# Hybrid GLA and block-sparse attention layer on eight cores: score and mask in one 128-row matmul, with copies, additions and weight loads moved

**Profiler page.** One profiled execution on the slowest core, in us unless ns is written; L12 is line 12 of the kernel. 1 busy time (PEld: TensorE's weight loads), 2 busy tenths in 40 slices (PEclk: granted clock), 3 DMA queues, 4 the chain that ended last, 5 costly groups with the idle time before them and its releaser, 6 DMA issues.

```text
span 3918.5 us, 65030 instructions; the slowest of 8 cores (3899.6 to 3918.5 us)
## 1 busy us (share of the span) xinstructions
PE 3606.1 (92%) x18893; PEld 1572.1 (40%) x19254; DVE 2028.8 (52%) x4197; ACT 1908.8 (49%) x3858; POOL 26.2 (1%) x51
## 2 busy tenths in 40 slices
PE   6759899989999999999999999999999999998978
PEld 2324344433444444433344444343344444443333
DVE  2345364464656555464465656465365647456342
ACT  2345446455544536545453545645544554645531
POOL 1000000000000000000000000000000000000000
PEclk8869999999999999999999999999999999999989
DMA  9979843422434342342435343342344434342233
GB/s 230 216 166 170 184 162 105 175 98 108 162 140 170 130 175 98 130 151 108 151 119 203 110 152 139 121 169 78 119 162 153 160 140 162 116 165 97 87 132 137
DMA packets 97263, 562.99 MB, mean 144 GB/s; under 512 B 11823, under 2 KB 13183, under 8 KB 45220
## 3 DMA queue, kind: packets, MB, share of 16 engines
q1 hardware_dynamic: 87316, 529.63, 38.8%
q0 software_dynamic: 9616, 29.18, 5.4%
HBM read 544.96 MB, written 61.87 MB: 155 GB/s over the span
## 4 chain that ended last, share of the span: by engine, by line
PE 75%; DVE 10%; issue 6%; DMA 4%; ACT 4%; DVEq 0%; ACTq 0%; SPq 0%
PE ps L880 29%; PE ps L916 21%; PE ps L1041 7%; PE ps L1020 4%; PE ps L887 3%; PE ps L1029 2%; DVE s_rp L1409 2%; PE ps L906 1%; PE ps L867 1%; DVE s_x L1415 1%; DMA s_x<-w_ada 1%; DMA s_wslot<-wb 1%; DVE s_t L1428 1%; PE ps L840 1%; DMA s_wslot<-wb_in 1%
## 5 line engine op out<-in xcount | busy, mean ns | idle before, releaser
L880 PE MATMUL ps<-s_hT,s_wslot 128*128 128x512 bf16 x5473 | 1287.7, 383 | 46.6 <-DMA s_wslot<-wb 15.8
L1232 ACT ACTIVATE s_Pt<-ps,s_nbias 128x512 bf16<-128x512 f32 (+3 forms) x1280 | 728.7, 621 | 666.9 <-PE ps L1029 357.7
L916 PE MATMUL ps<-s_wslot,s_arena 128*128 128x512 bf16 x4017 | 924.5, 379 | 20.6 <-DMA s_wslot<-wb 16.4
L880 PEld LDWEIGHTS ps<-s_hT,s_wslot 128*128 128x128 bf16 x5632 | 539.8, 99 | 664.8 <-issue 77.2
L916 PEld LDWEIGHTS ps<-s_wslot,s_arena 128*128 128x128 bf16 x4096 | 398.0, 98 | 476.0 <-issue 18.5
L1526 DVE TENSOR_TENSOR s_arena<-s_arena 128x512 bf16<-128x512 bf16 x512 | 217.8, 425 | 636.2 <-ACT s_arena L1247 628.6
L1247 ACT ACTIVATE s_arena<-ps 128x512 bf16<-128x512 f32 x448 | 266.5, 595 | 399.8 <-PE ps L880 399.4
L1041 PE MATMUL ps<-s_Pt,s_Vint 128*128 128x512 bf16 (+3 forms) x1217 | 335.6, 352 | 30.9 <-issue 10.5
L887 PE MATMUL ps<-s_wslot,s_hT 128*128 128x512 bf16 x1507 | 342.2, 382 | 23.1 <-DMA s_wslot<-wb_in 11.5
L1499 DVE TENSOR_TENSOR s_Pt<-s_Pt,s_Mown 128x256 bf16<-128x256 bf16 (+1 forms) x512 | 126.7, 255 | 290.9 <-ACT s_Pt L1232 277.2
L1020 PE MATMUL ps<-s_Qt,s_Kt 64*128 64x512 bf16 (+3 forms) x1280 | 245.0, 356 | 29.1 <-ACT s_Pt L1232 24.2
(11 more groups left out here) (175 smaller groups left out, 3006.8 us busy)
## 6 DMA issues: line engine op xcount, KB each, us to landing
s_wslot<-wb SPq DMA_DIRECT2D x256, 1024.0 KB, 4.9
s_wslot<-wb_in SPq DMA_DIRECT2D x93, 1024.0 KB, 5.5
s_R<-x SPq DMA_DIRECT2D x128, 512.0 KB, 8.5
s_wslot<-wb_out SPq DMA_DIRECT2D x32, 1024.0 KB, 8.7
out<-s_x SPq DMA_DIRECT2D x60, 512.0 KB, 6.3
wb<-w_ff POOLq DMA_DIRECT2D x16, 1024.0 KB, 36.7
s_arena<-w_ada SPq DMA_DIRECT2D x4, 2048.0 KB, 21.2
s_x<-w_ada SPq DMA_DIRECT2D x8, 1024.0 KB, 12.4
```

The source lines that it names most:

```text
L880: mm = e.matmul(ps[k][:, :], lhsT=wv(sl)[:, kc, c0:c0 + 128], rhs=hT[w][:, kc, :], start=(kc == 0), stop=(kc == 7))
L916: mm = e.matmul(ps[k][:, :], lhsT=uT[:, fc, tt * 128:(tt + 1) * 128], rhs=wv(sl)[:, fl, :], start=(fc == 0), stop=(fc == 31), skip_group_c ...
L1232: e.activation(out=Pt[:, (2 * st + par) % NPT, lo:TB], in_=ps[k][:, lo:TB], func=AF.Exp, bias=nbias[:, h:h + 1], scale=1.0).then_inc(free[ ...
```

**Starting point.**

- median of 3 executions: 3921.98 us (3918.1 to 4012.21)
- the profiled execution: 3920.25 us; span of the core shown 3918.5 us
- spans of the 8 cores: 3899.6 to 3918.5 us
- mean granted TensorE clock: 0.969 to 0.972
- TensorE matmul busy: 3606.1 us (92%)
- VectorE busy: 2028.8 us (52%)
- ScalarE busy: 1908.8 us (49%)
- GpSimd busy: 26.2 us (1%)
- chain that ended last: PE 75%, DVE 10%, issue 6%, DMA 4%, ACT 4%

**Computes.**

```python
def reference(x, c, ...):                      # BATCH 32, SEQ 2048, D_MODEL 1024, D_FF 4096
    shift_a, scale_a, gate_a, shift_m, scale_m, gate_m = split(silu(c) @ w_ada + b_ada, 6)
    h = rmsnorm(x, g_mix) * (1 + scale_a) + shift_a
    gq, gk, gv, gr, gg, mq, mk, mv = split(h @ w_in)
    log_a = log_sigmoid(gg @ w_gla_gate + b_gla_gate) / 16
    o_gla = gla_mixer(gq, gk, gv, log_a)       # 4 heads, dk 64, dv 128, chunks of 64, running state
    o_gla = rmsnorm(o_gla, g_gla_out) * silu(gr)
    o_moba = moba_mixer(mq, mk, mv, rel_bias)  # 8 heads of 64: own block of 256 keys, causal, and the
                                               # 3 earlier blocks with the largest q . mean(k); softmax
    y = concat([o_gla, o_moba]) @ w_out
    x = x + gate_a * y
    h = rmsnorm(x, g_mlp) * (1 + scale_m) + shift_m
    x = x + gate_m * (square(relu(h @ w_ff1)) @ w_ff2)
    return rmsnorm(x, g_final)
```

**Modification.** It has several parts.
- Keys with one-hot rows of their block in the other 64 rows are staged, for blocks with T of 2 or 3, in two tiles that lie in the residual tile R (rows 0 and 1 of it); GpSimd issues the copies, two for each pair of heads and each 512 keys. The queries lie in two tiles Qa, one for each head of a pair, whose other 64 rows hold that head's mask (T of 2 or 3) or zeros. A score is now one 128-row matmul for each head in every block, and the mask matmuls are gone.
- The x of the next block goes for two of its four row tiles into hT[0], not into R.
- GpSimd does the addition of the output projection to x, the two subtractions of the gate sums (from block 1 on), and the multiplication with g_gla_out, which is applied to the transposed GLA rows and no longer to the gate rows.
- The GLA's inter-chunk query is one tile of 128 rows, and the state Sb has a zeroed half for each head.
- From block 2 on, a weight load is issued at the place in the list where its slot is last used.
- rp, the gated product, has two buffers.

```diff
+            if n == 2:
+                self.steady = len(self.items)
             self.front(n)
             self.ticks(n)
         for tt in range(NT):
             self.items.append(("fin", self.nb - 1, tt))
         for tt in range(NT):
             self.items.append(("so", self.nb - 1, tt))
+
+    def sync_items(self):
+
+        order = []
+        for i, it in enumerate(self.items):
+            place = i
+            if it[0] == "w" and i >= self.steady:
+                place = min(i, max(self.steady, self.used_at[it[1], it[2] - 1]))
+            order.append((place, i))
+        return [self.items[i] for _, i in sorted(order)]
...
-                    if ch == 0 and tt in (1, 3) and here:
-                        add(("gz2" if tt == 1 else "gz3", n))
+                    if ch == 0 and tt == 1 and here:
+                        add(("gz2", n))
...
+            for c in range(T + 1 if here else 0):
+                self.stage(n, 0, c)
...
+    def stage(self, g, pr, c):
+        if g % self.nblk >= 2:
+            self.items.append(("ks", g, pr, c))
...
-                add(("sc", g, st, pr, 2 * j + c, lo, j if mask and j < i1 else None, fix, self.nfix))
+                add(("sc", g, st, pr, 2 * j + c, lo, fix, self.nfix))
+                if pr < 3 and ti % 4 == 3:
+                    self.stage(g, pr + 1, ti // 4)
...
-    Qt = sb("Qt", (128, 4, TB), BF16)
+    Qa = [sb("Qa%d" % i, (128, 4, TB), BF16) for i in range(2)]
...
+    hx = h0.bitcast(F32).rearrange("p (t d) -> p t d", d=D)
+    kst = [R[:, i, :].bitcast(BF16) for i in range(2)]
+    Sbh = Sb[:].rearrange("p (b a) n -> p b a n", a=2)
...
+        def scale_gla(e, c):
+            csl = slice(c % NT * 128, (c % NT + 1) * 128)
+            freed(e, ("btr", c))
+            e.wait_ge(bcast_in, 48)
+            e.tensor_tensor(out=attnT[:, 0:4, csl], in0=attnT[:, 0:4, csl], in1=A(goutT, 0, [[4, 128], [1, 4], [0, 128]]), op=ALU.mult).then_inc(go_s, 1)
+
+        def add_residual(e, g, i):
+            ch, tt = i // 4, i % 4
+            freed(e, ("op", g, i))
+            if ch == 0:
+                e.wait_ge(x_in[tt], x_res_count(g))
+                if g and g < nb - 1:
+                    e.wait_ge(x_out[tt], 16 * g)
+            e.tensor_tensor(out=xsum(g)[:, tt, ch * 512:(ch + 1) * 512], in0=R[:, tt, ch * 512:(ch + 1) * 512], in1=rp[i % 2][:], op=ALU.add).then_inc(x1_done, 1)
+
+        def gate_differences(e, g):
+            e.wait_ge(cum_s, 4 * g + 2)
+            for o, last in ((gsp, 63), (eC, 127)):
+                e.tensor_tensor(out=o.rearrange("p (c t) -> p c t", t=128), in0=cum.rearrange("p (c t) -> p c t", t=128),
+                                in1=A(arena, 3072 + last, [[8192, 128], [128, 8], [0, 128]]), op=ALU.subtract).then_inc(cum_s, 1)
...
-            for it in plan.items:
+            for it in plan.sync_items():
...
                     if m and tt == 0:
+                        ready(e, ("qk", m - 1, 3))
+                    elif m and tt == 2:
                         gla_read(e, m - 1)
                     if m == 1 and tt == 0:
                         ready(e, ("am", 10))
-                    e.dma_start(out=R[:, tt, :], in_=x_d.ap()[b, T * TB + tt * 128:T * TB + (tt + 1) * 128, :]).then_inc(x_in[tt], 16)
+                    e.dma_start(out=xin(m, tt), in_=x_d.ap()[b, T * TB + tt * 128:T * TB + (tt + 1) * 128, :]).then_inc(x_in[tt], 16)
...
+                    if tt == 0 and T >= 2:
+                        ready(e, ("sc", plan.steps_before[m] + plan.block_steps(m) - 1, 1))
...
+            for it in plan.items:
+                kind = it[0]
+                if kind == "ks":
+                    _, g, pr, c = it
+                    if pr == 0 and c == 0:
+                        e.wait_ge(x1_done, 8 * g)
+                        e.wait_ge(khb_in, 16)
+                        e.dma_start(out=kst[0][64:128, :], in_=khb.ap()[:, :]).then_inc(hot_in, 16)
+                        e.dma_start(out=kst[1][0:64, :], in_=khb.ap()[:, :]).then_inc(hot_in, 16)
+                        freed(e, ("K", g, 3))
+                    if pr:
+                        sc_done(e, g, pr - 1, c)
+                    keys = slice(c * TB, (c + 1) * TB)
+                    e.dma_start(out=kst[0][0:64, keys], in_=Kt[0:64, pr, keys]).then_inc(kst_in[c], 16)
+                    e.dma_start(out=kst[1][64:128, keys], in_=Kt[64:128, pr, keys]).then_inc(kst_in[c], 16)
+                elif kind == "op" and pool_adds(it[1]):
+                    add_residual(e, it[1], it[2])
+                elif kind == "gz2" and pool_adds(it[1] - 1):
+                    gate_differences(e, it[1])
+                elif kind == "gla" and it[2] == 7 and it[1] > 0:
+                    scale_gla(e, it[3])
...
-                        for t_ in range(NT):
-                            freed(e, ("btr", 4 * g + t_))
+                        e.wait_ge(go_s, 4 * g + 4)
...
-                            mm = e.matmul(ps[k][:, h * 128:(h + 1) * 128], lhsT=qBz[h % 2][:, h // 2, csl], rhs=Sb[:, h // 2, :], start=False, stop=True)
+                            mm = e.matmul(ps[k][:, h * 128:(h + 1) * 128], lhsT=qB[:, h // 2, csl], rhs=Sb[:, h, :], start=False, stop=True)
...
+                    if T >= 2 and kt % 4 == 0:
+                        e.wait_ge(kst_in[kt // 4], 32 * plan.kst[g, pr, kt // 4])
                     for par in range(2):
                         k = begin(e, ("sc", st, par))
-                        r0 = 64 * par
-                        mm = e.matmul(ps[k][:, lo:TB], lhsT=Kt[r0:r0 + 64, pr, kt * 128:(kt + 1) * 128], rhs=Qt[r0:r0 + 64, pr, lo:TB],
-                                      start=True, stop=(mj is None))
-                        if mj is None:
-                            mm.then_inc(full[k], 1)
-                    if mj is not None:
-                        for par in range(2):
-                            k = at["sc", st, par][0]
-                            r0 = 64 * par
-                            hot = A(cb, r0 * 288 + r0 + (2 * pr + par) * 8 + mj, [[288, 64], [0, 128]])
-                            e.matmul(ps[k][:, lo:TB], lhsT=hot, rhs=maskT[r0:r0 + 64, lo:TB], start=False, stop=True).then_inc(full[k], 1)
+                        keys = (kst[par] if T >= 2 else Kt[:, pr, :])[:, kt * 128:(kt + 1) * 128]
+                        e.matmul(ps[k][:, lo:TB], lhsT=keys, rhs=Qa[par][:, pr, lo:TB], start=True, stop=True).then_inc(full[k], 1)
...
-                    e.activation(out=Qt[:, pr, :], in_=ps[k][:, :], func=AF.Identity, scale=0.125).then_inc(free[k], 1)
+                    e.activation(out=Qa[0][0:64, pr, :], in_=ps[k][0:64, :], func=AF.Identity, scale=0.125)
+                    e.activation(out=Qa[1][64:128, pr, :], in_=ps[k][64:128, :], func=AF.Identity, scale=0.125).then_inc(free[k], 1)
...
-                    e.activation(out=sq[:], in_=Qt[:], func=AF.Square).then_inc(qsq, 1)
+                    e.activation(out=sq[0:64, :, :], in_=Qa[0][0:64, :, :], func=AF.Square)
+                    e.activation(out=sq[64:128, :, :], in_=Qa[1][64:128, :, :], func=AF.Square).then_inc(qsq, 1)
...
-                    e.activation(out=maskT[:], in_=ps[k][:, :], func=AF.Copy).then_inc(free[k], 1)
+                    for pr in range(4):
+                        ac = e.activation(out=Qa[0][64:128, pr, :], in_=ps[k][64:128, :], func=AF.Identity, scale=cf[64:128, 332 + 2 * pr:333 + 2 * pr])
+                    ac.then_inc(mt_s, 1)
...
-                        e.activation(out=Sb[:], in_=Sf[:], func=AF.Copy).then_inc(Sb_s, 1)
+                        e.activation(out=Sbh[0:64, :, 0, :], in_=Sf[0:64, :, :], func=AF.Copy)
+                        e.activation(out=Sbh[64:128, :, 1, :], in_=Sf[64:128, :, :], func=AF.Copy).then_inc(Sb_s, 1)
...
+                elif kind == "mt":
+                    g = it[1]
+                    k = ready(e, ("mt", g))
+                    for pr in range(4):
+                        if pr == 3:
+                            e.wait_ge(mt_s, masked(g) + 1)
+                        ins = e.tensor_scalar(out=Qa[1][0:64, pr, :], in0=ps[k][0:64, :], scalar1=cf[0:64, 333 + 2 * pr:334 + 2 * pr], scalar2=None, op0=ALU.mult)
+                    ins.then_inc(free[k], 1)
...
-                    if i:
-                        e.wait_ge(x1_done, n)
+                    if i > 1:
+                        e.wait_ge(x1_done, n - 1)
                     elif g:
                         e.wait_ge(x2_done, 8 * g)
-                    e.tensor_tensor(out=rp[:], in0=ps[k][:, :], in1=gate_a[:, ch * 512:(ch + 1) * 512], op=ALU.mult).then_inc(free[k], 1)
-                    freed(e, ("op", g, i))
-                    if ch == 0:
-                        e.wait_ge(x_in[tt], x_res_count(g))
-                        if g and g < nb - 1:
-                            e.wait_ge(x_out[tt], 16 * g)
```

(92 more changed lines are left out.)

53 lines of the change are left out of this document (31 added, 22 removed).

**After the run.** New time over old: 1.0153, so slower.

The changed kernel takes 3978.4 and 3980.75 us, against 3918.1 and 3921.98 us before: the ratio is 1.0153, with a 95% interval of 1.0136 to 1.0169, so it is 1.5% slower, about 60 us. Some executions of every kernel here took longer because the cores of one die ran at a lower granted clock; they count in no comparison. The time lies above the predicted range of 3822 to 3922 us, and on the other side of the time before.

A forecast was written before the change was run, and what follows sets the result against it. The prediction took TensorE, busy 92% of the span, to bound the kernel. From 3922 us it took 30 us for matmuls and 25 us for waits on VectorE, giving 3867 us, range 3822 to 3922.

The forecast's parts named there:

- placing the loads earlier brings next to nothing: Weight loads: waits for weights do not appear among TensorE's steady waits, so issuing them earlier gains next to nothing.
- The strongest slower way: GpSimd's queue falls behind in the front or slows VectorE: 15 fronts wait 8 us longer each, 4012 us; slower: chance 0.06.
- The matmul term: TensorE's score steps: masked ones save about 40 us, long unmasked ones give 10 us back; net about 30 us less.
- The term for VectorE's waits: TensorE's waits for VectorE in the fronts make 70 us; about a third, 25 us, goes as VectorE loses work.
- ScalarE's copies would be hidden at 49% busy: ScalarE gets some 100 us more of half-height copies, expected to be hidden since it is 49% busy.

The follow-up runs named there:

- the kernel with loads in list order: The whole change, but weight loads are issued at their place in the list as before the change; 3855.6 to 3859.4 us, ratio to before 0.9834.

**Why the prediction was wrong.**

**The main cause.** The changed kernel is 60 us slower because weight loads, placed at their slot's last use, were moved ahead of the output stores in the one queue that issues both. A load that waits for a slot holds all that stands behind it. The residual addition may not overwrite rows that are not yet stored. Before, the first store went out 15 to 18 us ahead of the first product and had landed 8.5 to 13 us before the addition needed it; in the changed kernel it goes out 7 us after that product in 8 of the 14 steady fronts, and at most 6 us ahead of it in the others. In all 14 the first addition starts 0.1 us after the store's landing, VectorE stops after two products, and TensorE waits. With the early placement alone taken out the kernel took 3855.6 to 3859.4 us, 120 us less than with it and 1.7% less than before the change. With loads placed early but never past a store or a reload of x it took 3860.5 and 3860.8 us. With loads allowed past the stores, but not past the reload, it took 3971.4 to 3990.2 us, with the same waits as the whole change.

**The step that failed: "placing the loads earlier brings next to nothing".** The term stood at nothing, and it measured 120 us of loss. As to the gain its ground was right: in the steady part TensorE did not wait for weights, and the one such wait behind it, 15.8 us at the last block's MLP, is all that the early loads took away. But the prediction asked only what the moved loads would gain, and not what they would pass. The gap was there to read: the stores are four transfers in the same queue, and a residual addition has a wait for them in its code, though in the trace before that wait never showed, since the stores had landed 8.5 us or more ahead.

**The strongest slower way was named with the wrong mechanism.** The prediction put it in GpSimd, slow at additions, subtractions and copies, with 8 us more waiting in each of 15 fronts. The fronts did grow, by 97 us over 15, but that this lies near the 120 us named is luck. An addition is slower there (1.27 us against 0.69), but the additions fit the 1.7 us in which TensorE makes the next product. With them and the subtractions moved back to VectorE, in the kernel with loads in list order, the time rose from 3858 to 3878 us.

**The matmul term was right inside the step and left out its edge.** The forecast was that two 64-row score matmuls ran side by side, so that the 150 us of mask matmuls were worth only 30. A step takes 0.43 us from scores to values now, with mask or without; it took 0.54 with mask and 0.32 without. Over 384 steps with mask and the roughly 100 long ones without, that is 384 x 0.11 - 100 x 0.11, about 31 us. But the distance was taken from the first score only. Ahead of a 64-row score the last full-height matmul held TensorE for 0.312 us, and ahead of a 128-row score it holds it for 0.216 us. Over some 600 steps that is about 57 us more, so the term is near 88 us and not 30. Both figures are distances in the traces; no run changes the matmuls alone. The Trainium skill, page "TensorEngine Tiling (Array Packing)", section "Tiling Modes", states that different tiles can run their loads and matmuls in parallel, with two tiles of 64 rows each; the 0.23 us for a pair of 512 columns, against 0.44 us for a pair of full height, agrees.

**The term for VectorE's waits was mis-sized, by two effects against each other.** The forecast was that a third of 70 us of waiting in the front would go. GpSimd's additions did shorten the front, from 517 to 494 us over 15 fronts. But the wait for the gate rows at the norm's transposes grew from 17.3 to 79.5 us even with the stores in time, while the 26.7 us for s_nbias at the same place went. The product that makes the gate rows now reads the bank itself, after the sigmoid, and so the bank is free only then; and ScalarE makes 4.0 us of gate factors and, in blocks with a mask, 2.4 us of mask copies between the first sigmoid and the second. The gate factors were moved there by the change, and the prediction gave that move no term. That ScalarE's copies would be hidden at 49% busy rested on an average over the span, while here the order of its work decided. With the gate factors put back in their old place, and loads in list order, the wait was 26.1 us and the time 3788.0 to 3797.9 us, 3.3% less than before the change. The waits that made 70 us are then 40 us, about the fall that was forecast.

**The account.** From the best of these kernels, 3788 to 3798 us, the place of the gate factors costs 60 to 70 us, and the early loads 120 us more, which makes the 3979 us measured. Shown by runs are these two and the 20 us of the additions and subtractions. From before the change to that best kernel it is 130 us: about 88 us of it are the matmuls, worked out from distances in the trace, and 20 us the additions. The last 20 us or so stay open, the GLA's merged tiles, the dropped products and the clock among them. The kernel with loads in list order took 3858 us, close to the forecast of 3867, but that is luck too: the matmul term was 57 us too small, and the 60 to 70 us of the gate factors were not in the sum.

**What to carry to other kernels.**

Before an item is moved forward in an in-order queue, list what it passes and what each of those is waited for by; a wait that never shows in the profile may be one that is met by a few microseconds, and the trace tells the margin (here 8.5 to 13 us from the store's landing to the addition). Measure what a small matmul costs from the instruction ahead of it to the one behind it, not from its own start (here 0.10 us a step were missed, 57 us in all). When a product frees a bank, the time of its last operand is part of the bank's life, so read what the slower engine does between two such products, not its busy share. An experiment that delays one transfer has to be checked for what stands behind it before its time is believed.

**What the runs showed of the hardware.**

TensorE ran at half clock after waits of 6.5 to 7 us, so such a wait costs more than itself. In the kernel with loads in list order the granted clock was 0.50 for the 32 transposes behind 7 us without matmuls. In the whole change 16 matmuls of 512 columns took 5.34 us after a wait of 6.54 us, against 3.63 us for the 16 ahead of it; the granted clock was 0.51 in the 5 us around their start:

```profile
1476.00:1489.00 13.00, 9.82 (x65) 4.12 (x64) 5.90 (x28) 2.14 (x3) 0.00 (x0) 1.00 0.86 268
1489.00:1494.00 5.00, 1.63 (x4) 0.58 (x5) 2.37 (x12) 0.00 (x0) 3.74 (x3) 0.51 0.76 302
```

A 64-row matmul behind a full-height one cost something where they met: the full-height matmul of 512 columns ahead of a 64-row score held TensorE for 0.312 us, and ahead of a 128-row score for 0.216 us (medians of 595 and 596 places).

GpSimd's work slows some of VectorE's instructions. A comparison of 64 elements that takes 0.23 us on VectorE took up to 1.95 us, and the small scaling after it up to 1.75 us, where GpSimd was adding or subtracting; the products of 512 elements with one operand in PSUM stayed at 0.69 us beside them. In start us, us, group, VectorE in the whole change:

```profile
1491.42 0.69 DVE L1529 TENSOR_TENSOR s_rp<-ps,s_gate_a 128x512 f32<-128x512 f32 x1 [8.70 <-POOL s_x L752]
...
1493.16 1.57 DVE L1505 TENSOR_TENSOR s_selt<-s_gmx,s_m 128x64 f32<-128x64 f32 x1
1494.84 1.75 DVE L1508 TENSOR_SCALAR s_attT<-s_selt 128x128 bf16<-128x128 f32 x1
```

The Trainium skill, page "GPSIMD Engine Reference", section "1. Specifications", states contention of GpSimd with VectorE's instructions that have two SBUF inputs or run in a two-port mode. The comparison has two inputs in SBUF, and the trace agrees.
